# Two alternating pairs of input buffers for the token-shift linears, and two mixtures made on GpSimd

**Profiler page.** How to read it: one execution, slowest core, us unless ns; L and a number is a source line. 1 busy time by engine, 2 the same in 40 slices (tenths; PEclk the granted TensorE clock), 3 DMA queues, 4 the chain that set the end, 5 groups by cost and what they waited for, 6 DMA issues and landing times.

```text
span 2653.9 us, 51148 instructions
## 1 busy us (share of the span) xinstructions
PE 2530.8 (95%) x21671; PEld 2141.4 (81%) x21671; DVE 1517.2 (57%) x2061; ACT 1101.0 (41%) x1620; POOL 166.6 (6%) x173
## 2 busy tenths in 40 slices
PE   7899998999999999999999899999999999999999
PEld 5877777755569898855569899999999799988998
DVE  5868874311145656411127766666666866677665
ACT  2556653211134444311125544455444344455443
POOL 0034440000000302000000000000002000000000
PEclk9999998999999999999999999999999999999999
DMA  8601123479967373459995045544554545543453
GB/s 343 265 7 51 66 82 138 191 312 404 419 259 284 113 261 120 159 219 404 416 386 222 33 169 182 189 144 150 184 189 148 160 142 178 187 143 128 173 181 123
DMA packets 75433, 525.73 MB, mean 198 GB/s; under 512 B 9058, under 2 KB 12258, under 8 KB 12514
## 3 DMA queue, kind: packets, MB, share of 16 engines
q1 hardware_dynamic: 74080, 513.13, 51.2%
q10 hardware_dynamic: 1154, 9.72, 0.9%
HBM read 518.28 MB, written 1.05 MB: 196 GB/s over the span
## 4 chain that ended last, share of the span: by engine, by line
PE 79%; DVE 12%; DMA 4%; ACT 3%; issue 2%; SPq 0%; POOL 0%; DVEq 0%; ACTq 0%; PEldq 0%
PE ps L1445 14%; PE ps L1400 8%; PE ps L1507 6%; PE ps L989 5%; PE ps L991 5%; PE ps L990 5%; PE ps L1401 4%; DMA ring<-in_stream 3%; PE ps L1511 3%; PE ps L1539 3%; DVE arena L2428 2%; DVE wl L2428 2%; PE ps L1545 2%; DVE arena L2434 2%; PE ps L1571 2%
## 5 line engine op out<-in xcount | busy, mean ns | idle before, releaser
L2428 DVE TENSOR_TENSOR wl<-ring,wh 128x2048 fp32r<-128x2048 f32 x244 | 561.7, 2303 | 336.7 <-ACT wh L1831 321.7
L1831 ACT ACTIVATE wh<-ring 128x2048 fp32r<-128x2048 f32 x244 | 466.3, 1912 | 421.1 <-PE ps L1401 209.7
L1400 PE MATMUL ps<-hx,wh 128*128 128x512 f32 x1024 | 362.5, 396 | 1.3 <-DVE wl L2428 1.3
L1831 ACT ACTIVATE arena<-ps 128x512 f32<-128x512 f32 (+3 forms) x293 | 155.0, 541 | 413.7 <-PE ps L991 152.1
L989 PE MATMUL ps<-hx,wh 128*128 128x256 f32 x1072 | 308.9, 288 | 12.5 <-DVE wl L2428 6.8
L990 PE MATMUL ps<-hx,wl 128*128 128x256 f32 x1072 | 304.7, 284 | 0.0
L991 PE MATMUL ps<-hx,wh 128*128 128x256 f32 x1072 | 304.7, 284 | 0.0
L1445 PE MATMUL ps<-hidh,wh 128*128 128x256 f32 x1024 | 290.5, 284 | 1.0 <-DVE hidl L2428 1.0
L1445 PE MATMUL ps<-hidl,wh 128*128 128x256 f32 x1024 | 289.9, 283 | 0.0
L1445 PE MATMUL ps<-hidh,wl 128*128 128x256 f32 x1024 | 289.8, 283 | 0.0
L1401 PE MATMUL ps<-hx,wl 128*128 128x256 f32 x1024 | 287.2, 280 | 0.0
(11 more groups left out here) (320 smaller groups left out, 4861.6 us busy)
## 6 DMA issues: line engine op xcount, KB each, us to landing
ring<-in_stream SPq DMA_DIRECT2D x378, 1024.0 KB, 4.9
under<-in_stream SPq DMA_DIRECT2D x76, 1024.0 KB, 9.8
spare<-in_stream SPq DMA_DIRECT2D x30, 1024.0 KB, 12.3
arena<-in_wcmp ACTq DMA_DIRECT2D x2, 2048.0 KB, 11.3
arena<-arena SPq DMA_DIRECT2D x32, 71.0 KB, 2.3
arena<-in_lora ACTq DMA_DIRECT2D x1, 2048.0 KB, 12.9
arena<-in_atm ACTq DMA_DIRECT2D x1, 1697.0 KB, 7.2
arena<-arena SPq DMA_DIRECT2D x32, 35.5 KB, 2.5
```

The costliest lines, as they stand in the source:

```text
L1400: mm(o.rearrange("p (a s) -> p a s", a=2), w[0], hx[:, :, k, :], start=k == 0, stop=False, skip_group_check=True)
L1831: return nc.scalar.activation(out, in_, ACT.Copy)
L2428: return v.tensor_tensor(out, a, b, op)
```

**Timings so far.**

| what | value |
|---|---|
| median of 3 runs | 2655.26 us (2654.26 to 2666.96) |
| the profiled execution: its span | 2653.9 us |
| PE busy, whole span | 2530.8 us, 95% |
| DVE, ACT, POOL busy, whole span | 57%, 41%, 6% |
| PE busy, 68 to 92 us (of 24.00) | 22.50 us |
| DVE busy, 68 to 92 us (of 24.00) | 20.52 us |
| one `ada` block on DVE: the first, the later ones | 1.28 us, 2.35 us |
| ACT evicts the group-0 linears 0, 1, 2 at | 50.98, 56.74, 62.50 us |
| first filler matmuls behind the twelfth linear, at | 118.09 us |
| ACT starts on the last low-rank tile at | 140.48 us |
| granted TensorE clock, 126 to 130, 130 to 134, 134 to 138 us | 1.00, 0.57, 1.00 |

**Computes.**

```python
xx = 0.5 * (h[t - 1] + h[t + 1]) - h          # token shift, edges padded
m_j = h + xx * mu[j]                          # j = 0..5
r, k, v = m_0 @ W_r, m_1 @ W_k, m_2 @ W_v     # 1024 x 1024 each
w_in = tanh(m_3 @ w1)                         # two directions of 64
a_in = m_4 @ a1                               # two directions of 64
g_in = sigmoid(m_5 @ g1)                      # two directions of 128
```

**Patch.** There is a second input pair, `mix2`, in an arena made 2608 words larger. Even mixtures go to (`hh`, `hl`), odd ones to `mix2`. The splitting of mixture j+1 and the making of mixture j+2 stand at i = 1 of a group in place of i = 3. GpSimd makes mixtures 4 and 5: 4 in a third buffer, 5 in buffer 0 once mixture 2 is split. The filler matmuls of this stage and the `given_back` signals are gone. Three landing semaphores become one.

```diff
+        mixb.append(spare[:, 2 * C * S:3 * C * S].rearrange("p (c s) -> p c s", c=C))
...
+        MIX_IN = [(hh, hl), (mix2[:, 0], mix2[:, 1])]
+        MIX_OF = (0, 1, 0, 1, 2, 0)
...
             def mix():                                   # TensorE
                 for j in range(3):
                     for i in range(4):
-                        linear(Q0["rkv"] + 4 * j + i, LO["rkv"] + 4 * j + i, parts_of=None if i else f"mix{j}", given_back="given_back" if i == 3 else None)
-                kept_busy(6)
-                linear(Q0["lora"], LO["lora"], half=0, parts_of="mix3", given_back="given_back")
-                kept_busy(5)
-                linear(Q0["lora"], LO["lora"] + 1, half=1, parts_of="mix4", given_back="given_back")
-                linear(Q0["lora"] + 1, LO["lora"] + 2, parts_of="mix5")
+                        linear(Q0["rkv"] + 4 * j + i, LO["rkv"] + 4 * j + i, parts_of=None if i else f"mix{j}", at=MIX_IN[j % 2])
+                for h in range(2):
+                    linear(Q0["lora"], LO["lora"] + h, half=h, parts_of=f"mix{3 + h}", at=MIX_IN[(3 + h) % 2])
+                linear(Q0["lora"] + 1, LO["lora"] + 2, parts_of="mix5", at=MIX_IN[1])
...
                 def mix_split(u):                        # ScalarE
+                    if u >= 2:
+                        wait_done(act, LAST_READ[f"mix{u - 2}"])
+                    if u >= 4:
+                        act.wait_ge(ev("mixed_aside"), u - 3)
                     for i in range(4):
-                        if u and i < 3:
-                            act.wait_ge(ev("given_back"), 3 * (u - 1) + i + 1)
-                        elif u:
-                            wait_done(act, LAST_READ[f"mix{u - 1}"])
-                        split_pair(f"mix{u}", mixb[u % 2], i)
+                        split_pair(f"mix{u}", mixb[MIX_OF[u]], i, given=u < 4)
...
-                        if i == 3:
+                        if i == 1:
                             mix_split(j + 1)
...
                 for j in range(3):                       # VectorE
                     for i in range(4):
-                        if i == 3:
+                        if i == 1:
                             parted(j + 1)
-                            mixed(j + 2 if j < 2 else 5)
+                            if j < 2:
+                                mixed(j + 2)
                         prep(Q0["rkv"] + 4 * j + i + PREP)
                         if (j, i) in ADA_AT_MIX:
                             ada_blocks(1)
-                        if (j, i) == (2, 2):
-                            mixed(4)
-                parted(4)
-                parted(5)
+                for u in (4, 5):
+                    dve.wait_ge(ev("mixed_aside"), u - 3)
+                    dve.sem_inc(src_ready, 4)
+                    parted(u)
...
+            def mix_aside():                             # GpSimd
+                pool.wait_ge(src_ready, 4 * (VER["mix0"] + 1))
+                for j in (4, 5):
+                    if j == 5:
+                        pool.wait_ge(h_ready, 4 * (VER["mix2"] + 1))
+                    to = mixb[MIX_OF[j]]
+                    K(tt(to, xx, gmu[:, 8 * j:8 * j + C, None].to_broadcast([P, C, S]), ALU.mult))
+                    K(tt(to, to, hf, ALU.add))
+                    edge = to[:, :, 0:S:S - 1]
+                    tt(edge, edge, medge[:, 8 * j:8 * j + C, None].to_broadcast([P, C, 2]), ALU.add).then_inc(ev("mixed_aside"), 1)
...
             def rwkv():                                  # VectorE
+                wait_done(dve, LAST_READ["mix5"])
```

More of the change, by code:

```diff
@@ L579, in build @@
         small = sb("small", [P, 4 * C + 4 * C + C + C])
-        ARENA = 26192
+        ARENA = 28800
         arena0 = nc.sbuf_base
@@ L635, in build @@
         ADAR = mixa.take(512)
+        MIX2 = mixa.at + -(arena0 // 4 + mixa.at) % 64
+        assert MIX2 + 2 * C * S <= mixa.end
+        mix2 = nc.alloc_sbuf_tensor_at("mix2", [P, 2, C, S], F32R, offset=arena0 + 4 * MIX2)
+        MIX_IN = [(hh, hl), (mix2[:, 0], mix2[:, 1])]
+        MIX_OF = (0, 1, 0, 1, 2, 0)
         ADA_AT = {1: arena[:, 2064:4112], 4: arena[:, 2064:4112], 5: arena[:, 2064:4112]}
@@ L643, in build @@
         ADA_LAST = {g: max(a for a, (h, _) in enumerate(ADA_LIST) if h == g) for g in range(6)}
-        wa_, wb_, wc_ = Area(arena, 0, ARENA - KEEP), Area(spare, 0, 6144), Area(under, 0, 2 * PREP * BLK)
+        wa_, wb_, wc_ = Area(arena, 0, ARENA - KEEP - 2608), Area(spare, 0, 6144), Area(under, 0, 2 * PREP * BLK)
         def work(n):
@@ L679, in build @@
         c_landed, x_moved = sem("c_landed"), sem("x_moved")
-        cs, rw_side, at_side, cmp_side = sem("constants_landed"), sem("rwkv_side_landed"), sem("att_side_landed"), sem("cmp_landed")
+        cs, side = sem("constants_landed"), sem("side_tables_landed")
+        RW_SIDE, AT_SIDE, CMP_SIDE = 32, 48, 80
         landed = [sem(f"landed{i}") for i in range(RING)]
@@ L811, in build @@
         hh2, hl2 = in2[:, 0], in2[:, 1]
-        INPUT = {"sb": (hh2, hl2), "moba": (hh2, hl2)}
+        INPUT = {"sb": (hh2, hl2), "moba": (hh2, hl2), "mix1": MIX_IN[1], "mix3": MIX_IN[1], "mix5": MIX_IN[1]}
         def lin_of(name):
@@ L960, in _ @@
             sp.wait_ge(x_moved, 32)
-            sp.wait_ge(rw_side, 32)
-            sp.wait_ge(at_side, 16)
+            sp.wait_ge(side, RW_SIDE)
+            sp.wait_ge(side, AT_SIDE)
         @block.tensor
@@ L1745, in nsa_compress @@
             def nsa_compress():
-                pe.wait_ge(cmp_side, 32)
+                pe.wait_ge(side, CMP_SIDE)
                 pe.wait_ge(ev("kp"), 1)
@@ L1843, in prep, with split_pair @@
                 copy(wh[:, q % PREP, :], ring[:, s, :]).then_inc(wh_ready, 1)
-            def split_pair(name, src, i):
-                act.wait_ge(src_ready, 4 * VER[name] + i + 1)
+            def split_pair(name, src, i, given=True):
+                if given:
+                    act.wait_ge(src_ready, 4 * VER[name] + i + 1)
                 copy(INPUT.get(name, (hh, hl))[0][:, 2 * i:2 * i + 2, :], src[:, 2 * i:2 * i + 2, :]).then_inc(hh_ready, 1)
@@ L1884, in given @@
                     if i < 3:
-                        act.wait_ge(ev("given_back"), 15 + 3 * n + i + 1)
+                        act.wait_ge(ev("given_back"), 3 * n + i + 1)
                     else:
@@ L1937, in rwkv @@
             def rwkv():
-                act.wait_ge(rw_side, 32)
+                act.wait_ge(side, RW_SIDE)
                 act.wait_ge(ev("start"), 2)
@@ L2049, in rwkv @@
                     split_pair("rwo", rT, i)
-                act.dma_start(atm, d["atm"]).then_inc(at_side, 16)
+                act.dma_start(atm, d["atm"]).then_inc(side, 16)
             def experts(i):
@@ L2265, in woven @@
                     for j in range(2):
-                        act.dma_start(WC[j], d["wcmp"][:, 4096 * j:4096 * j + 4096].rearrange("p (l e) -> p l e", l=32)).then_inc(cmp_side, 16)
+                        act.dma_start(WC[j], d["wcmp"][:, 4096 * j:4096 * j + 4096].rearrange("p (l e) -> p l e", l=32)).then_inc(side, 16)
                 tiles = POST_TILES[name]
@@ L2382, in ada0 @@
                 prep(1)
-                act.dma_start(lora2, d["lora2"]).then_inc(rw_side, 16)
-                act.dma_start(rwm, d["rwm"]).then_inc(rw_side, 16)
+                act.dma_start(lora2, d["lora2"]).then_inc(side, 16)
+                act.dma_start(rwm, d["rwm"]).then_inc(side, 16)
             steps = {"ada0": ada0, "ada4": lambda: None, "ada5": lambda: None, "mix": mix, "rwkv": rwkv, "nsa": lambda: woven("nsa"), "moba": lambda: woven("moba"),
@@ L2408, in _ @@
                     if name == "dilA":
-                        act.wait_ge(at_side, 16)
+                        act.wait_ge(side, AT_SIDE)
                     linears(name)
@@ L2596, in parted @@
                 def parted(j):
-                    split(f"mix{j}", mixb[j % 2])
+                    split(f"mix{j}", mixb[MIX_OF[j]])
                 for i in range(4):
@@ L2630, in rwkv @@
             def rwkv():
-                dve.wait_ge(rw_side, 32)
+                dve.wait_ge(side, RW_SIDE)
+                wait_done(dve, LAST_READ["mix5"])
                 K(v.memset(S0, 0.0))
@@ L2810, in experts @@
                 if i == 0:
-                    dve.wait_ge(at_side, 16)
+                    dve.wait_ge(side, AT_SIDE)
                 else:
@@ L3384, in _ @@
             pool.wait_ge(cs, CS_N)
-            pool.wait_ge(rw_side, 32)
+            mix_aside()
+            pool.wait_ge(side, RW_SIDE)
             rwkv()
-            pool.wait_ge(at_side, 16)
+            pool.wait_ge(side, AT_SIDE)
             for name in ("dilA", "dilB"):
@@ L3410 @@
     arrays.update(mats=MATS_A, rwm=RWM_A, atm=ATM_A)
-    nc = bacc.Bacc("TRN2", target_bir_lowering=False, num_devices=1)
+    nc = bacc.Bacc("TRN2", target_bir_lowering=False, num_devices=1, dynamic_dma_scratch_size=4096)
```

**Estimate beforehand.** TensorE was taken to bound the stage while its weights' low parts come in time. Late preparations +3.6 us and tail -7.9 us gave -4.3; 1.3 us was taken back, from 2655.3 to 2652.0 us, between 2646.0 and 2658.0.

**Effect.** Run time stayed within half a per cent, up by 0.44%.

| | before | after |
|---|---|---|
| median | 2661.19 us (20 runs, 2648.75 to 2667.65) | 2671.47 us (20 runs, 2664.59 to 2683.28) |
| after / before | | 1.0044, 95% interval 1.0034 to 1.0054 |
| the profiled execution: its span | 2653.9 us | 2681.4 us |
| of that, last two splits of mixture 0 to first product of the recurrence | 98.3 us | 114.0 us |
| granted TensorE clock, 45 to 150 us | 0.97 | 0.87 |

The change costs 11.7 us (0.44%; 9.0 to 14.4). More runs of the kernel before have moved its median from 2655.26 to 2661.19 us.

The account below looks back on a forecast made before the run.

Parts of the forecast that it names:

- took back 1.3 us from its gain: Allowance against the summed -4.3 us, for VectorE working beside GpSimd and a clock perhaps falling to 0.57 without fillers.
- one of GpSimd's passes over 2048 elements: GpSimd's mixtures were counted as four passes of about 2 x 2.6 us.
- GpSimd's mixtures were taken as nearly free: GpSimd's passes for mixtures 4 and 5 would be done long before the low-rank tail.
- preparations 2.9, 4.0 and 0.5 us late: Weight preparations behind splits, mixture and `ada` block at i = 1: 7.4 us late in place of 3.8, +3.6 us.
- low-rank tail: Stretch after the twelfth linear: 14.5 us against 22.4, -7.9 us, with about 3 us waiting for mixture 4's parts.
- the fear that the clock would fall there: Slower case: half clock through mixtures 4 and 5 costs 6.5 us, with late preparations at the full 3.6 us: 2657.5 us.

**Why the prediction was wrong.**

The forecast was a gain of about 3 us, to 2652.0 us and between 2646.0 and 2658.0; measured was a loss of 11.7 us by the ratio, 10.3 by the medians, to 2671.47 us. Of the 19.5 us between the two times 5.9 come from the starting point: the forecast began at 2655.26 us, the median of three runs, and twenty runs of the same kernel gave 2661.19, which itself lies outside the range. The direction was wrong all the same.

**What made the kernel slower.** GpSimd's multiplications and additions held up VectorE's instructions, and VectorE was the engine that TensorE waited for. Beside them two splits took 4.69 us in place of 1.47, a weight preparation 6.27 in place of 2.28, and the eight instructions of mixture 3 took 10.50 in place of 3.25: 14.5 us. With GpSimd's work taken out the kernel came down by about 14 us, from 1.0044 to 0.9991 of before; with that work alone added to the kernel before, it took 12.7 us more (1.0048, interval 1.0032 to 1.0063). Both directions agree, so the cause is shown and not only argued. Writes alone did nothing: with memsets in their place the ratio was 1.0001.

**The step that failed.** The forecast took back 1.3 us from its gain, for VectorE working beside GpSimd and for a slower clock together. The term was there and was sized at a tenth of the 14 us measured, from no row of VectorE beside GpSimd. The trace of the kernel before has such rows in a late stage:

```profile
2043.91 3.21 DVE L2428 TENSOR_TENSOR wl<-ring,wh 128x2048 fp32r<-128x2048 f32 x1 [2.78 <-ACT wh L1831]
```

```profile
2043.05 1.93 POOL L3334 TENSOR_TENSOR arena<-cols,arena 128x1024 f32<-128x1024 f32 x1
2044.93 3.97 POOL L3334 TENSOR_TENSOR arena<-cols,arena 128x1024 f32<-128x1024 f32 x1
```

A preparation of 2.29 us took 3.21, and GpSimd's next instruction 3.97 in place of 1.93. The mean of 2612 ns in the earlier trace rows, from which the forecast took 5.2 us for one of GpSimd's passes over 2048 elements, is a mean of such short and long ones; those passes took 3.8 to 3.9 us where VectorE did not hold them up.

GpSimd's mixtures were taken as nearly free because they would be done in time, and they were: mixture 5 was ready at 103.4 us and first read at 146.05. What counted was not when they end but which instructions of VectorE run meanwhile. The second pair of GpSimd instructions waits for the splits of mixture 2, and so begins exactly where VectorE begins mixture 3, with a preparation behind it that TensorE is about to need: TensorE waited 11.4 us for it.

The Trainium skill has the rule behind this term. "SBUF — State Buffer", section "Who interferes with whom", says that "A DVE instruction with two SBUF inputs contends with a GpSimd instruction that reads SBUF", not with one that only writes; DVE is VectorE. Its section "SBUF: two separate sides" says that whichever of the two starts first has the shared ports for its whole instruction, while the other stands still. The traces agree: a VectorE instruction issued at 95.19 us, 0.2 us behind GpSimd's start, took 3.83 us where its neighbours take 0.47, and beside memsets the durations stayed at 1.48, 2.28 and 3.26 us.

**The splits and the next mixture moved from the fourth linear of a group to the second (i = 3 to i = 1).** The forecast counted preparations 2.9, 4.0 and 0.5 us late in the three groups, 7.4 us in place of 3.8, a loss of 3.6 us. The waits were right: without GpSimd's work they were 2.9, 4.1 and 0.5 us. Too small was what follows them, as the forecast looked for a falling clock in the tail alone. In the trace without GpSimd's work the linear behind the longest wait took 8.6 us, from the preparation's end at 95.1 to 103.69 us, in place of 5.76, at a clock of 0.52 from 97.5 to 101 us; the one behind the wait of 2.9 us took 7.6. So from its first tile to the end of its twelfth linear that kernel took 75.5 us, against 67.1 before: 8.4 us more, where 3.6 had been forecast. With splits and mixture back at i = 3, still without GpSimd's work, the same stretch took 67.7 us, while the low-rank tail grew from 14.8 to 16.2. By whole times moving them back was worth 4.3 us without GpSimd's work and 5.6 us with it. In the kernel after, the wait was 11.4 us and the linear behind it took 8.4.

**The low-rank tail.** Forecast at 14.5 us in place of 22.4. It took 14.8 us (127.52 to 142.27) without GpSimd's work and 16.3 us in the kernel after. The gain of this term was nearly right, and so was the fear that the clock would fall there: it was 0.57 from 147 to 150 us in the kernel after, while it stayed at 1.00 in the tail of 14.8 us. Not tried was whether the missing fillers cost this.

**The sum.** Taking the changes out one after the other splits the loss: GpSimd's work +14.1 us, the place at i = 1 +4.3, and all the rest -6.6. That these come to the whole loss is no check, since each is the difference of two neighbouring runs in the chain. The three ratios behind them have intervals of 2.7 to 5.2 us to either side, so the two small parts are known to a few us only; the first is clear of noise. The profiled executions give the same order for the changed stage: +13.6, +5.3 and -3.1 us. What the rest holds was not taken apart: the shorter tail (16.2 us with both causes removed) and the two mixtures that VectorE no longer makes are in it.

**What to carry to other kernels.**

Before work moves from VectorE to GpSimd, ask what both read from SBUF and which VectorE instructions will run beside it; count nearly the whole length of each large GpSimd instruction as time of VectorE where VectorE is busy (here 14.5 us for four of about 4). If it must move, put it where VectorE waits anyway, which was not tried here (in the kernel after VectorE was idle for 5.9 us ahead of 82.2 us and for 6.8 us ahead of 119.0), or cut it in pieces: with GpSimd's work in eighths the kernel was 5.6 us over before in place of 11.7. An engine that is only 57% busy over the whole span may still be the one in whose order every microsecond counts.

**What the runs showed of the hardware.**

- The holding-up depends on the kind of access. GpSimd instructions with two SBUF inputs stopped VectorE instructions with two; memsets over the same 2048 elements, 1.8 us each, did not.
- It goes both ways, and the waiting engine need not get the next turn. With long instructions on both sides, in the kernel after, they took turns: an addition of GpSimd's over 16 elements lasted 2.16 us at 54.48 us, beside a preparation, against 0.29 at 103 us. With GpSimd's work in pieces, a 256-element instruction lasted 9.69 us, through fourteen VectorE instructions without a gap, and went through only behind the last of them.
- Waiting shows as a long duration of the instruction, not as idle time before it. VectorE's busy time from 94.9 to 106 us is 11.0 of 11.1 us, though over 7 us of it were spent waiting; only durations by instruction, against the same instruction elsewhere, give it away.
- The holding-up is not confined to VectorE instructions with two tensor inputs. In the kernel before a `TENSOR_SCALAR` over 256 elements, with one tensor and one column of scalars, took 2.01 us at 2052.86 us beside a GpSimd instruction, against 0.37 us each later (two in 0.74 at 2116.51).
- A two-input GpSimd instruction took 3.8 to 3.9 us over 2048 elements and 1.93 us over 1024 where VectorE did not hold it up: twice the elements, twice the time. The mean of 2.6 us over 1024 is that of six instructions between 1.92 and 3.97 us.
